# Two adaLN modulation layers: TensorE products in the mixers and norms, or VectorE products in the feed-forward layers

### Which function is being tuned?

```python
def _adaln(cond, w, b):                       # w: 1024 x 6144, one for each of two layers
    return jnp.split(jax.nn.silu(cond) @ w + b, N_MOD, axis=-1)

for i in range(DEPTH):                        # DEPTH = 2
    need_ctx = i < DEPTH - 1
    sh1, sc1, g1, sh2, sc2, g2 = [m[:, None, :] for m in _adaln(c, p['w_ada'], p['b_ada'])]
    csh1, csc1, cg1, csh2, csc2, cg2 = _adaln(c_ctx, p['w_ada'], p['b_ada'])
    h = x * (1.0 + sc1) + sh1
    hc = xc * (1.0 + csc1) + csh1
    ...
    x = _layer_norm(DEEPNORM_ALPHA * x + g1 * y, p['ln1_g'], p['ln1_b'])
    h = x * (1.0 + sc2) + sh2
    x = _layer_norm(DEEPNORM_ALPHA * x + g2 * _conv_ffn(h, ...), p['ln2_g'], p['ln2_b'])
    if need_ctx:
        ...
```

### Which lines change?

The modulation weights are stored transposed, in blocks of 128 outputs by 1024 inputs, two to a slot. The two conditioning rows are brought to all partitions, and ScalarE applies silu once for each load of them. One VectorE instruction for each block and conditioning vector multiplies the block by the row and sums it into one column of MOD. 64 blocks (layer 0 and the first 16 of layer 1, for both vectors: 128 instructions) stand in the first four feed-forward layers, in tiles 3 to 18 of each, two instructions to a tile. The 32 blocks that are left (one vector) stand in the joint feed-forward layer of the second block, three to a pair of tiles; they share slots that were laid out anew for this. The bulk of the stream stays the same: 48 MB of modulation weights. The row copies, the transposing matmuls and all modulation matmuls in the mixers and the norms are gone. A helper pe_busy is added and nothing calls it.

```diff
-SECTIONS = ([("ffn1_0", 33), ("ada", 1), ("ab_in", 1), ("ada", 3)] + [("ab_in", 1), ("ada", 1)] * 4
...
+SECTIONS = ([("ffn1_0", 33), ("ab_in", 7), ("alibi", 2), ("ab_out", 4), ("ffn2_0", 33), ("ple_p_0", 1), ("ple_g_0", 4), ("ffn1_1", 33),
+             ("c_k", 1), ("c_g", 1), ("c_k", 3), ("c_v", 4), ("c_q", 4), ("c_z", 4), ("c_out", 4), ("ffn2_1", 33), ("ple_p_1", 1),
+             ("ple_g_1", 4), ("l0_in", 9), ("rpb", 2), ("l0_out", 4), ("l0_ffn", 56),
+             ("l1_in", 5), ("l1_uq", 6), ("l1_ukv", 2), ("l1_out", 4), ("l1_ffn", 33)])
+ADA_PAIRS = range(2, 10)
...
+                if ffn < 4 and j % 3 == 2 and j // 3 in ADA_PAIRS:
+                    LOADS.append(ROW["ada"] + len(ADA_AT))
+                    ADA_AT.append(len(LOADS) - 1)
+                    FREED.append(("ada", len(ADA_AT)))
...
-                mm = pe.matmul(ps[32 * g:32 * g + 32, b, 0:2 * P],
-                               cond[:, c, :, :].rearrange("p i j -> p (i j)"),
-                               w[:, c, :], start=(c < 4), stop=(c >= 4), skip_group_check=True)
...
+        def dve_ada(a, u, layer, block, j):
+
+            w = slot(ADA_AT[a])[:, u * D:(u + 1) * D]
+            return dve.scalar_tensor_tensor(w if layer and block >= 16 or j else ada_out[:, :], w, 1.0, cond[j][:, :], ALU.mult, ALU.mult,
+                                            accum_out=MOD[:, layer, block, j:j + 1])
+
+        def dve_ada_both(f, n):
+
+            a = len(ADA_PAIRS) * f + n // 2
...
+            if n % 2 == 0:
+                dve.wait_ge(*loaded(ADA_AT[a]))
+            layer, block = divmod(2 * a + n % 2, 48)
+            for j in range(2):
+                done = dve_ada(a, n % 2, layer, block, j)
+            if n % 2:
+                done.then_inc(ada_done, 1)
...
                 hidden(t)
                 if t + 1 < NT:
                     dve_low(i0 + 3 * t + 5)
+                if f < 4 and (t + 1) // 2 in ADA_PAIRS:
+                    dve_ada_both(f, t + 1 - 2 * ADA_PAIRS.start)
...
-            fill = (lambda: pe_ada(12),) * 2
+            fill = (None, None)
...
-            act_layer_norm("ffn1_0", 24)
+            act_layer_norm("ffn1_0")
...
         def pool_program():
-            pool_ada()
+            return
```

More of the change, by code:

```diff
@@ L33 @@
     ("ple_p_1", 1), ("ple_g_1", 4),
-    ("ada_0", 24), ("ada_1", 24), ("l0_in", 9), ("rpb", 2), ("l0_out", 4),
-    ("l0_ffn", 2 * NPAIR + 12), ("l1_in", 5), ("l1_uq", 6), ("l1_ukv", 2), ("l1_out", 4), ("l1_ffn", 3 * NPAIR),
+    ("ada", 32), ("l0_in", 9), ("rpb", 2), ("l0_out", 4),
+    ("l0_ffn", 4 * NPAIR + 6), ("l1_in", 5), ("l1_uq", 6), ("l1_ukv", 2), ("l1_out", 4), ("l1_ffn", 3 * NPAIR),
 ]
@@ L47 @@
     + [("sink", HEADS), ("b_cw", 16), ("b_cb", 4), ("b_ba", 4), ("b_bx", 4), ("b_lam", 4)]
-    + [("c_cw", 96), ("c_alog", 8), ("c_dt", 8), ("c_ng", 1), ("cond", 16), ("ada_b0", 48), ("ada_b1", 48)]
+    + [("c_cw", 96), ("c_alog", 8), ("c_dt", 8), ("c_ng", 1), ("ada_b0", 48), ("ada_b1", 48)]
     + [("q_gain", 1), ("k_gain", 1), ("cq_gain", 6), ("ckv_gain", 2)]
@@ L61 @@
           ("cosA", T), ("sinA", T), ("cosM", T), ("sinM", T),
-          ("after", 128), ("upto", 128), ("upto64", 64), ("minus16", 64), ("in32", 64), ("in64", 64), ("ident64", 64),
-          ("sum4", 32)]
+          ("after", 128), ("upto", 128), ("upto64", 64), ("minus16", 64), ("in32", 64), ("in64", 64), ("ident64", 64)]
 CCOL = {}
@@ L104 @@
 PREV = []
[L107 to L111, removed]
 def _plan():
@@ L126, in _plan @@
             for k in range(NPAIR):
-                slots = [load, load + 1]
-                LOADS.extend(ROW[name] + 2 * k + j for j in range(2))
+                slots, down = [load, load + 1], load + 2
+                LOADS.extend(ROW[name] + r for r in (2 * k, 2 * k + 1, 2 * NPAIR + k, 3 * NPAIR + k))
                 FREED.extend(("wl", t0 + 5 * k + 3 + j) for j in range(2))
[L130 to L135, removed]
+                ADA_AT.extend((down, load + 3))
+                FREED.extend(("ada", len(ADA_AT) - 1 + j) for j in range(2))
+                load += 4
                 for half in range(2):
@@ L140, in _plan @@
                 proj += 1
-                TILES.append((down, True, k % 2))
+                TILES.append((down, True, 0))
                 TAKEN.append(("pj", proj))
@@ L145, in _plan @@
                     if k % 2 == 0:
-                        LOADS.append(ROW[name] + 2 * NPAIR + 6 + k // 2)
+                        LOADS.append(ROW[name] + 4 * NPAIR + k // 2)
                         FREED.append(("wl", t0 + (5 + j) * NPAIR + min(k + 1, NPAIR - 1) + 1))
@@ L245, in end, with build_program @@
         return self.sem, len(self.names)
-def build_program(nc, wstream, params, consts, xin, cin, pin, wab, out):
+def build_program(nc, wstream, params, consts, xin, cin, pin, wab, crow, out):
     with ExitStack() as top:
@@ L291, in build_program @@
         hT, sg, cg = (put(n, [4, T], over=("hsc", 4096 * i)) for i, n in enumerate(("hT", "sg", "cg")))
[L292 to L295, removed]
+        cond = [put("cond_x", [D]), put("cond_ctx", [D], over=("hsc", 8192))]
+        e_tmp = put("e_tmp", [T])
         att_small = put("att_small", [3, 16])
@@ L298, in build_program @@
         ln_sum, ln_sq = put("ln_sum", [4, T], over=("hsc", 0)), put("ln_sq", [KC, T], over=("hsc", 4096))
-        ln_col = put("ln_col", [3, 2, KC, 2], over=("cond", 0))
-        ln_res = put("ln_res", [3, 2, KC], over=("cond", 512))
+        ln_col = put("ln_col", [3, 2, KC, 2])
+        ln_res = put("ln_res", [3, 2, KC])
         free = put("free", [3296])
+        ada_out = put("ada_out", [D], over=("free", 0))
         ps = top.enter_context(nc.psum_tensor("ps", [P, 8, 512], F32))
@@ L318, in build_program @@
         slot_loaded = [sem(f"slot_loaded{i}") for i in range(RING)]
-        rows_written = [sem(f"rows_written{i}") for i in range(4)]
         high_part, low_part = sem("high_part_done"), sem("low_part_done")
@@ L322, in build_program @@
         gate_up_done, down_done = sem("gate_up_done"), sem("down_done")
-        ada_done, ada_copied = sem("ada_slot_done"), sem("ada_copied")
+        ada_done, in_cond = sem("ada_slot_done"), [sem("in_cond_x"), sem("in_cond_ctx")]
         x_high, x_low = sem("x_high_done"), sem("x_low_done")
@@ L336, in build_program @@
         ple_proj, ple_gate, x_ple, ple_bias = (sem(n) for n in ("ple_proj", "ple_gate", "x_ple", "ple_bias"))
-        mod_ready, mod_rows = sem("mod_ready"), sem("mod_transposed")
-        cond_ready = sem("cond_ready")
+        mod_ready = sem("mod_ready")
+        cond_ready = [sem("cond_x_ready"), sem("cond_ctx_ready")]
         scored, maxed, exped, normed = (sem("att_" + n) for n in ("scored", "maxed", "exped", "normed"))
@@ L453, in tile_done @@
             return signal[name], value
[L457 to L471, removed]
-                mm = pe.matmul(ps[32 * g:32 * g + 32, b, 0:2 * P],
-                               cond[:, c, :, :].rearrange("p i j -> p (i j)"),
-                               w[:, c, :], start=(c < 4), stop=(c >= 4), skip_group_check=True)
-                if c == KC - 1:
-                    mm.then_inc(ada_done, 1)
@@ L478, in act_ada @@
[L478 to L505, removed]
-        def dve_adaln():
[L508 to L518, removed]
+        def act_cond(j):
+            act.dma_start(cond[j][:, :], crow[:, j, :]).then_inc(in_cond[j], 16)
@@ new lines, in act_cond_silu @@
+        def act_cond_silu(j, load):
+            act.wait_ge(in_cond[j], 16 * load)
+            act.activation(cond[j][:, :], cond[j][:, :], ACT.Silu).then_inc(cond_ready[j], 1)
+        def dve_ada(a, u, layer, block, j):
+            w = slot(ADA_AT[a])[:, u * D:(u + 1) * D]
+            return dve.scalar_tensor_tensor(w if layer and block >= 16 or j else ada_out[:, :], w, 1.0, cond[j][:, :], ALU.mult, ALU.mult,
+                                            accum_out=MOD[:, layer, block, j:j + 1])
@@ new lines, in dve_ada_both @@
+        def dve_ada_both(f, n):
+            a = len(ADA_PAIRS) * f + n // 2
+            if n == 0:
+                if f == 0:
+                    dve.wait_ge(cond_ready[0], 1)
+                dve.wait_ge(cond_ready[1], (1, 2, 2, 3)[f])
+            if n % 2 == 0:
[5 more added lines that the diff above has]
+                done.then_inc(ada_done, 1)
@@ new lines, in dve_ada_x, with dve_plus_bias @@
+        def dve_ada_x(k, u):
+            a = 4 * len(ADA_PAIRS) + 2 * k + (u > 0)
+            block = 16 + 3 * k + u
+            if u == 1:
+                dve.wait_ge(*loaded(ADA_AT[a]))
+            if block < 48:
+                done = dve_ada(a, (1, 0, 1)[u], 1, block, 0)
+                if u != 1 or block == 47:
+                    done.then_inc(ada_done, 1)
+        def dve_plus_bias(layer, blocks, conds, ones_at):
+            n = blocks.stop - blocks.start
+            b = PCOL[f"ada_b{layer}"]
+            m = MOD[:, layer, blocks, conds]
```

(125 more changed lines are left out.)

39 lines of the change are left out of this document (removed).

### What did one profiled run look like?

One profiled execution on the slowest core, in us unless ns is written; L12 is line 12 of the kernel. 1 busy time (PEld: TensorE's weight loads), 2 busy tenths in 40 slices (PEclk: granted clock), 3 DMA queues, 4 the chain that ended last, 5 costly groups with the idle time before them and its releaser, 6 DMA issues.

```text
span 2294.1 us, 39767 instructions
## 1 busy us (share of the span) xinstructions
PE 2213.0 (96%) x17214; PEld 2007.9 (88%) x17214; DVE 1293.3 (56%) x1955; ACT 1106.0 (48%) x1743; POOL 54.6 (2%) x100
## 2 busy tenths in 40 slices
PE   7999989999999999999999999999999989999998
PEld 7998779998999899879998876988888886779997
DVE  4556755547545766465557447654444664576665
ACT  5444555445444554355446637453333453465554
POOL 0000010000000001110000000000000000000000
PEclk9999999999999999999999999999999999999999
DMA  7545556554454545566442211122222433304441
GB/s 287 191 182 192 206 202 240 183 184 182 169 200 168 204 191 198 201 229 235 177 177 106 92 74 38 38 74 94 111 115 104 160 119 126 111 19 178 175 182 54
DMA packets 52639, 353.63 MB, mean 154 GB/s; under 512 B 8176, under 2 KB 8560, under 8 KB 10224
## 3 DMA queue, kind: packets, MB, share of 16 engines
q1 hardware_dynamic: 48672, 347.10, 40.4%
q10 hardware_dynamic: 720, 3.58, 0.4%
q0 software_dynamic: 3072, 0.40, 0.1%
HBM read 349.61 MB, written 1.05 MB: 153 GB/s over the span
## 4 chain that ended last, share of the span: by engine, by line
PE 89%; DVE 6%; ACT 3%; issue 1%; DMA 1%; SPq 0%; ACTq 0%; DVEq 0%
PE ps L815 14%; PE ps L816 14%; PE ps L817 14%; PE ps L2637 5%; PE ps L2639 5%; PE ps L2638 5%; PE ps L428 3%; PE ps L429 2%; PE ps L430 2%; PE ps L989 2%; PE ps L1604 2%; PE ps L1047 1%; PE ps L2387 1%; PE ps L2389 1%; PE ps L2388 1%; PE ps L1062 1%
## 5 line engine op out<-in xcount | busy, mean ns | idle before, releaser
L388 DVE TENSOR_TENSOR wl<-ring,wh 128x1024 fp32r<-128x1024 f32 x404 | 475.8, 1222 | 279.4 <-ACT wh L383 279.2
L815 PE MATMUL ps<-xs,wh 128*128 128x256 f32 x1760 | 503.3, 286 | 26.0 <-DVE wl L402 9.7
L816 PE MATMUL ps<-xs,wl 128*128 128x256 f32 x1760 | 501.6, 285 | 0.0
L817 PE MATMUL ps<-xs,wh 128*128 128x256 f32 x1760 | 501.5, 285 | 0.0
L383 ACT ACTIVATE wh<-ring 128x1024 fp32r<-128x1024 f32 x404 | 403.5, 1050 | 183.2 <-PE ps L817 130.3
L815 PEld LDWEIGHTS ps<-xs,wh 128*128 128x128 f32 x1760 | 341.7, 194 | 29.0 <-issue 12.6
L816 PEld LDWEIGHTS ps<-xs,wl 128*128 128x128 f32 x1760 | 341.8, 194 | 0.0
L817 PEld LDWEIGHTS ps<-xs,wh 128*128 128x128 f32 x1760 | 341.6, 194 | 0.0
L815 PE MATMUL ps<-hh,wh 128*128 128x256 f32 x880 | 249.1, 283 | 0.7 <-DVE hl L950 0.7
L816 PE MATMUL ps<-hh,wl 128*128 128x256 f32 x880 | 249.0, 283 | 0.0
L817 PE MATMUL ps<-hl,wh 128*128 128x256 f32 x880 | 249.0, 283 | 0.0
(11 more groups left out here) (470 smaller groups left out, 4138.7 us busy)
## 6 DMA issues: line engine op xcount, KB each, us to landing
ring<-wstream SPq DMA_DIRECT2D x328, 1024.0 KB, 4.9
ada_rows<-ada_stage POOLq DMA_DIRECT2D x96, 4.0 KB, 4.3
CN<-consts ACTq DMA_DIRECT2D x1, 1136.0 KB, 5.2
X<-xin SPq DMA_DIRECT2D x4, 256.0 KB, 5.4
ring<-wstream SPq DMA_DIRECT2D x2, 512.0 KB, 7.0
X<-cin ACTq DMA_DIRECT2D x1, 1024.0 KB, 8.7
out<-X SPq DMA_DIRECT2D x4, 256.0 KB, 2.5
PT__65<-pin ACTq DMA_DIRECT2D x1, 512.0 KB, 6.0
```

Source lines behind the costliest of these rows:

```text
L388: dve.tensor_tensor(lo, tile_of(i), hi.bitcast(F32), ALU.subtract).then_inc(low_part, 1)
L815: pe.matmul(out, wh[:, w, c, :], x_hi, start=start, stop=False, skip_group_check=True)
L816: pe.matmul(out, wl[:, w, c, :], x_hi, start=False, stop=False, skip_group_check=True)
L817: return pe.matmul(out, wh[:, w, c, :], x_lo, start=False, stop=True, skip_group_check=True)
```

### What were the times without the change?

| | before |
|---|---|
| median of 3 runs (lowest to highest) | 2293.03 us (2290.6 to 2293.27) |
| profiled execution, its time | 2295.41 us |
| profiled execution, its span | 2294.1 us |
| TensorE matmul, busy | 2213.0 us, 96% |
| TensorE weight load, busy | 2007.9 us, 88% |
| VectorE, busy | 1293.3 us, 56% |
| ScalarE, busy | 1106.0 us, 48% |
| GpSimd, busy | 54.6 us, 2% |
| mean granted TensorE clock | 0.99 |
| DMA | 353.63 MB, mean 154 GB/s |
| chain that ended last | PE 89%, DVE 6%, ACT 3%, issue 1%, DMA 1% |

### Did it help?

Faster: a run takes 1.5% less time than it did.

| | before | after |
|---|---|---|
| median (lowest to highest) | 2292.82 us (2290.6 to 2293.27) | 2256.96 us (2254.55 to 2257.56) |
| profiled execution, its time / its span | 2295.41 / 2294.1 us | 2257.56 / 2256.3 us |
| mean granted TensorE clock | 0.99 | 0.986 |

The ratio is 0.9845 (95% interval 0.9833 to 0.9858): 36 us, or 1.55%, faster. Each median is over four runs.

The account below looks back on a forecast made before the run. TensorE was taken to set the end nearly everywhere (busy 96% of the span, 89% of the chain). 38 + 4 + 1 - 8 - 6 - 1 = 28 us less gave 2265 us, range 2251 to 2282 us.

Parts of the forecast that it names:

- the modulation matmuls in the mixers: Modulation matmuls outside the norms stand in TensorE's chain, 38 us together, and all of it leaves TensorE.
- Waits that come into view in the mixers: Mixers' chains between ScalarE, VectorE and TensorE hid behind some of these matmuls; their waits come into view, 6 us lost.
- Weights that arrive sooner and transposes that go: The ring gets the next mixer's weights sooner, 4 us gained in all; the transposes give 1 us.
- VectorE in the feed-forward layers: Two added 1.22 us passes make VectorE busy 6.8 of 8.6 us a tile; almost no stall, 1 us lost.
- The rival by which late products would delay the hidden ones: In-order VectorE queue delays hidden products 0.7 us in each of 64 tiles, 45 us, ending at 2310 us; slower 0.08.
- The clock behind the four unfilled norms: Four norms losing their filling get a low clock as norm l1_1 has, some 2 us each, 8 us lost.

### Why was the prediction right, and where a term was off?

It forecast 2265 us in a range of 2251 to 2282; the kernel took 2256.96 us, inside the range and 8 us under the value.

**The main cause: the modulation matmuls in the mixers were on TensorE's critical path.** The prediction read 38 us of them from the trace (its stretches leave out one of the 36 slots, each 1 MB of weights and eight matmuls; with it they were busy for 39.1 us) and took the whole away. Put back alone into the kernel after, on constants, without loads or copies, they make it 30.8 us slower (2287.72 against 2256.96 us), and mixer c with its norm takes 250.36 us as it did before (250.39), against 229.61 us after. Cut down in the kernel before to one matmul of 16 columns a slot, with all loads and copies kept, they give 27.7 us. This step held.

**Waits that come into view in the mixers, put at 6 us: the difference held, its two terms did not.** The prediction had 38 - 6 = 32 us for what leaves the mixers, and 30.8 us were measured. But a slot's eight matmuls move what follows them by 1.19 us in the trace, while their busy time is 1.07. An estimate from that is 43 us for the 36 slots, and so 12 us that do not show in the time, so by this estimate both terms were too small by 5 to 6 us, and that they cancel is luck. The traces show where such time goes. TensorE's idle time in the mixers with their norms and the gate layer is 26.8 us after, and 22.2 us with the matmuls back; the longest wait in a mixer's own work, 4.4 us near the end of mixer c, is 2.2 us in three pieces with them back. And the clock is lower there without them (0.95 against 0.97 in mixer c), about 5 us of full clock in these stages. How much of the 12 us is clock was not tested.

**Weights that arrive sooner and transposes that go, put at 4 and 1 us: the sum held, not all of its reason.** With all the old matmuls put back on constants, in the mixers and the norms, the kernel with the new order of loads and without copies and transposes is 5.5 us faster than the kernel before (ratio 0.9976, 0.9967 to 0.9986); what the products cost VectorE is in that. About 2 us lie ahead of the first norm, where the four kernels with the new layout show no fall of the clock near 20 us and the three with the old layout do. The prediction did not argue that. No run separates the rest into weights, copies and transposes.

**VectorE in the feed-forward layers, put at 1 us: held.** In the part of ffn2_1 where each tile has two products, VectorE is busy for 103.7 of 138 us, 6.5 us a tile of 8.6 (6.8 were forecast), and the layer took 192.28 us instead of 192.19. The rival by which late products would delay the hidden ones, 45 us, does not occur: the product needs 1.22 us as the like pass did.

**The clock behind the four unfilled norms, put at 8 us: this term was mis-sized.** The clock does fall, to 0.50 for about 4 us behind norm c, as it did in the kernel before behind the norm l1_1, which held only its own matmuls. The step took from l1_1 that each such fall costs 2 us, by counting 21 matmuls where later stretches at full clock have about 35. But the comparison has to be with the same stretches of a norm that is filled. There TensorE runs at full clock and has holes: it waits for the parts that VectorE makes one after another. In the 10 us that begin 0.7 us ahead of the end of norm c, TensorE started 68 matmuls at full clock before, and 68 after, although the clock was low in the first 5.6 us of them; the norm itself has 8.68 us either way. The cleanest measure comes from the kernel with the mixers' matmuls back. When the norms' matmuls were put back as well, the four falls, 10 us of full clock, went and the others stayed where they were, and the time fell by 2.7 us in the profiled executions, by 1.7 us in the medians and 3.0 in the ratios, whose intervals overlap. In the kernel after itself, six matmuls on constants in each norm held the clock at 1.00 there and brought 0.4 us (2256.55 instead of 2256.96). That is less than the falls themselves cost: the fill gained 6.1 us in four stages of the profiled execution and lost 4.3 us in two others, where the clock fell instead. In the kernel before, with the mixers' matmuls cut down already, cutting the norms' too cost 4.1 us.

Added up along one path of runs, by the medians and for the first term by the ratio: 5.5 us for what went with the matmuls, less 1.7 us for the norms, and 30.8 us for the mixers' matmuls are 34.6 us; measured were 36 us (33 to 38). With 8 us for the clock the same sum gives the forecast's 28. So the value was 8 us off mainly because of that one term.

What stays open: whether filled norms cause the falls elsewhere that came with them in the kernel after, and why the norms' filling was worth 4.1 us in one surrounding, 1.7 us in another and 0.4 us in the third.

### What carries over to other kernels?

Work that needs one pass over weights and yields only a column can go to an engine that has idle time under the bottleneck: here 160 VectorE passes of 1.22 us went under TensorE's stretches, and no stage that took them on grew by more than 0.1 us, while the same work held TensorE for 1.07 us a slot in its own chain. Before charging a low clock, count the matmuls of the same stretch at full clock: where the engine waits for its operands anyway, half the clock costs less than its share. To price what leaves a stream of overlapping matmuls, take how far it moves the starts of the next ones, not its busy time. And put one engine's share back alone, on constants, when loads and copies left along with it: that tells the one from the other in one run.

### What did the runs show of the hardware?

- The granted clock stayed at 1.00 in norm c with six filling matmuls and fell to 0.50 (1.2 of 2.4 GHz) without, in a wait of 4.2 us in which TensorE had nothing to do. The Trainium skill, TensorE: Matmul & The Clock Gate, What's actually happening, says that the default state is the throttled one and that activity releases it; the two traces of this norm agree.
- Less missing clock is not less time. The four runs with filled norms had a mean clock of 0.989 to 0.992, those of the kernel after 0.986 to 0.988, and the medians are 2256.55 and 2256.96 us. With the mixers' matmuls back, filling the norms returned 10 us of full clock and 2.7 us of time in the profiled executions.
- The clock also fell where TensorE had not been idle. In mixer c of the kernel after (TensorE alone; busy, matmuls, clock, DMA share, GB/s) it goes to 0.5 with TensorE counted as busy throughout, while it works on 32 matmuls of a single column (from 795.17 us on, for 4.8 us); no run leaves these out, so the cause is not shown:

```profile
791.37:795.37 4.00, 4.00 (x37) 1.00 0.38 107
795.37:797.37 2.00, 2.00 (x20) 1.00 0.80 332
797.37:799.37 2.00, 2.00 (x11) 0.51 0.00 0
799.37:801.37 2.00, 2.00 (x31) 0.50 0.00 0
```

- A matmul of 16 columns with 128 stationary columns in fp32 kept TensorE busy for 0.30 us (10.84 us for 36) and moved what followed by 0.23 us. Eight matmuls of 256 columns with 32 stationary columns each, in four column groups of the array, were busy for 1.07 us together and moved what followed by 1.19 us; one of their records lasts 0.38 us, so they overlap. Cutting columns saved less here than their number says.
- A VectorE product of two fp32 operands from SBUF with its sum ran at the pace of a plain fp32 pass of two operands (medians of 1219 to 1222 ns against 1222 ns for 1024 elements), and the record that reads the sum out took 0.08 us more. The Trainium skill, Vector Engine (DVE) Microarchitecture Reference, Points that are easy to get wrong, warns that this form with two non-bf16 SBUF sources halves throughput; against the plain pass the trace shows no halving, and the measurement decides.
